# Output projection of a hybrid decoder layer by Strassen's scheme: seven block products in place of eight

## The edit

The output projection is cut into 2 x 2 blocks: tokens in halves of 256, output columns in halves of 512, channels in even and odd tiles. By Strassen's scheme (the form with 15 sums) seven block products take the place of eight. Their operands are block sums. Of the merged tiles, VectorE makes four sums for each pair of tiles (`sum_rows`), ScalarE rounds them, VectorE takes the low parts (`sum_rows_lo`); of an even tile only the first half of the tokens is still split by itself. Of the weights, VectorE makes four block differences t1 to t4 (`sum_out`), split as the blocks are. Block products that serve several results are added up in the PSUM banks, or copied out (`keep_first`) and added on VectorE (`rows_12`, `rows_22`). The residual rows of the input are loaded straight into the output buffer, and the two matmuls that added the last block's residual are gone. Of the normalisation, five of eight half rows go to ScalarE and GpSimd. The gate units gb2 and gb3 now all stand ahead of the up projections. The diff, cut to its core:

```diff
-     "gb0", "gb1", "up0", "gb2", "up1", "gb3", "up2", "up3"]
+     "gb0", "gb1", "gb2", "gb3", "up0", "up1", "up2", "up3"]
 NMAIN = len(UNITS)
-NOUT = 4
-NU = NMAIN + NOUT
+PAIRS = KT // 2
+HALF = SEQ // 2
+OUT_BLOCKS = ("b11", "b12", "b21", "b22")
+OUT_WEIGHTS = ("b11", "b21", "t1", "t2", "b22", "t3", "t4")
+OUT_ORDER = tuple((n, i) for n in range(len(OUT_WEIGHTS)) for i in range(2))
 COLUMNS = {"qa": 0, "fa": 512, "ia": 1024, "za": 1536, "qb": 2048, "kb": 2560, "vb": 3072, "zb": 3584,
...
+OUT_HI_AT = {110: (0, 0), 111: (0, 1), 118: (1, 0), 119: (1, 1), 121: (2, 0), 122: (2, 1)}
+OUT_LO_AT = {110: ((0, 0),), 111: ((0, 1),), 114: ((0, 2),), 115: ((0, 3),), 118: ((1, 0),), 119: ((1, 1),),
+         120: ((1, 2),), 121: ((1, 3),)}
+T1_AT = 116
+ON_POOL = ((0, 1), (0, 1), (1,), ())
...
+    def out_weights(n):
+        if n in (0, 5):
+            return x_hi[:, 0:PAIRS, :], x_lo[:, 0:PAIRS, :]
+        if n in (1, 6):
+            return x_hi[:, PAIRS:, :], x_lo[:, PAIRS:, :]
+        if n == 4:
+            return w_late[:, 0, :, :], w_late[:, 1, :, :]
+        u = UNITS.index({2: "up2", 3: "up3"}[n])
+        return by_pairs(w_hi[:, slot(u), :, :]), by_pairs(w_lo[:, slot(u), :, :])
...
+        u2, u3 = UNITS.index("up2"), UNITS.index("up3")
+        ring = {"b21": u2, "t4": u2, "b22": u3}
+        if name in ring:
+            return w_raw[:, ring[name] % 2, :].rearrange("p (j n) -> p j n", j=PAIRS)
+        return z_a[:] if name in ("b11", "t1", "t2") else z_b[:]
...
+        c = slice(i * P, i * P + P)
+        if name in ("b11", "b21", "t4"):
+            odd = {"b11": 0, "b21": 1, "t4": 1}[name]
+            c = slice(HALF + i * P, HALF + i * P + P) if name == "t4" else c
+            hi, lo = m_part(2 * j + odd)
+            return hi[:, c], lo[:, c]
+        k = {"t1": 0, "t2": 1, "t3": 2, "b22": 3}[name]
+        return s_part(s_hi, j)[:, k, c], s_part(s_lo, j)[:, k, c]
...
-            for t in range(TB):
-                bank = y_bank[half][t]
...
-                last_bank = (half, t) == (1, TB - 1)
-                if last_bank:
-                    pe.wait_ge(ax_lo_done, 1)
-                    nc.tensor.matmul(bank[:], id_r[:], ax_hi[:], start=True, stop=False)
...
+        for n, i in OUT_ORDER:
+            name = OUT_WEIGHTS[n]
+            bank, (b_hi, b_lo) = out_banks[name][i], out_weights(n)
+            first = name in ("b11", "t1", "t2", "t3")
+            if name == "b11":
+                pe.wait_ge(out_out[i], len(GROUPS) // 2 + 2)
+            elif name == "b21":
+                pe.wait_ge(first_kept, i + 1)
+            elif name == "t1":
+                pe.wait_ge(proj_out[i], NPROJ[NMAIN])
+            elif name in ("t2", "t3"):
+                pe.wait_ge(up_out[i + 2 * (name == "t3")], 2 * KT // 4)
+            elif name == "b22":
+                pe.wait_ge(pre_12, i + 1)
+            else:
+                pe.wait_ge(pre_21, i + 1)
+            for j in range(PAIRS):
+                if i == 0:
+                    if name in ("b11", "b21"):
+                        pe.wait_ge(m_lo_done, 2 * j + 1 + (name == "b21"))
+                    elif name == "t1":
+                        pe.wait_ge(s_lo_done, j + 1)
+                    wait_out_lo(pe, n, j + 1)
+                a_hi, a_lo = out_stationary(name, j, i)
+                nc.tensor.matmul(bank[:], a_hi, b_hi[:, j, :], start=first and j == 0, stop=False,
+                                 skip_group_check=True)
+                nc.tensor.matmul(bank[:], a_hi, b_lo[:, j, :], start=False, stop=False, skip_group_check=True)
+                mm = nc.tensor.matmul(bank[:], a_lo, b_hi[:, j, :], start=False, stop=j == PAIRS - 1,
+                                      skip_group_check=True)
+            mm.then_inc(y_full, 1)
...
         def round_merged(m):
             act.wait_ge(mix_done, m + 1)
-            nc.scalar.activation(m_hi[:, m, :], mix[:, m % 2, :], ACT.Copy).then_inc(m_hi_done, 1)
+            nc.scalar.activation(m_part(m)[0], mix[:, m % 2, m_columns(m)], ACT.Copy).then_inc(m_hi_done, 1)
+        def round_sums(j):
+            act.wait_ge(s_raw_done, 4 * (j + 1))
+            nc.scalar.activation(s_part(s_hi, j), s_raw[:], ACT.Copy).then_inc(s_hi_done, 1)
+        def split_out_hi(n, half):
+            name = OUT_WEIGHTS[n]
+            if half == 0:
+                wait_out_raw(act, name)
...
+            k = slice(2 * half, 2 * half + 2)
+            nc.scalar.activation(out_weights(n)[0][:, k, :], out_raw(name)[:, k, :], ACT.Copy).then_inc(out_hi, 1)
+        def keep_first(i):
+            wait_y_full(act, "b11", i)
+            nc.scalar.activation(first_sum[:, i, :], c11_bank[i][:], ACT.Copy).then_inc(first_kept, 1)
...
                 round_merged(m)
+                if m % 2:
+                    round_sums(m // 2)
         round_merged(KT - 1)
+        round_sums(PAIRS - 1)
         nc.scalar.preload_act_table_set("natural_log_exp_and_others")
-        split_hi(NMAIN + 3, 0)
-        split_hi(NMAIN + 3, 1)
-        act.wait_ge(m_lo_done, KT)
-        act.wait_ge(res_in[TB - 1], 16)
-        nc.scalar.activation(ax_hi[:], x_res[1][:, 1, 512:], ACT.Copy, scale=ALPHA).then_inc(ax_hi_done, 1)
+        for half in range(2):
+            split_out_hi(4, half)
+        for i in range(2):
+            keep_first(i)
+        for n in (3, 5, 6):
+            for half in range(2):
+                split_out_hi(n, half)
         for t in range(TB):
...
             dve.wait_ge(up_out[fb], m // 2 + 1)
             nc.vector.tensor_tensor(mx, mx, gb, ALU.add).then_inc(mix_done, 1)
             dve.wait_ge(m_hi_done, m + 1)
-            nc.vector.tensor_tensor(m_lo[:, m, :], mx, m_hi[:, m, :].bitcast(F32),
+            hi, lo = m_part(m)
+            nc.vector.tensor_tensor(lo, mix[:, m % 2, m_columns(m)], hi.bitcast(F32),
                                     ALU.subtract).then_inc(m_lo_done, 1)
...
+        def sum_rows(j):
+            if j:
+                dve.wait_ge(s_hi_done, j)
+                dve.wait_ge(s_lo_done, j)
+            even, odd = mix[:, 0, :], mix[:, 1, :]
+            n = 4 * j
+            nc.vector.tensor_tensor(s_raw[:, 0, :], even[:, HALF:], odd[:, HALF:], ALU.add).then_inc(s_raw_done, 1)
+            nc.vector.tensor_tensor(s_raw[:, 2, :], even[:, 0:HALF], even[:, HALF:],
+                                    ALU.subtract).then_inc(s_raw_done, 1)
+            dve.wait_ge(s_raw_done, n + 1)
+            nc.vector.tensor_tensor(s_raw[:, 1, :], s_raw[:, 0, :], even[:, 0:HALF],
+                                    ALU.subtract).then_inc(s_raw_done, 1)
+            dve.wait_ge(s_raw_done, n + 3)
+            nc.vector.tensor_tensor(s_raw[:, 3, :], odd[:, 0:HALF], s_raw[:, 1, :],
+                                    ALU.subtract).then_inc(s_raw_done, 1)
+        def sum_rows_lo(j):
+            dve.wait_ge(s_hi_done, j + 1)
+            nc.vector.tensor_tensor(s_part(s_lo, j), s_raw[:], s_part(s_hi, j).bitcast(F32),
+                                    ALU.subtract).then_inc(s_lo_done, 1)
+        def sum_out(name):
+            dst = out_raw(name)
+            if name == "t1":
+                wait_out_raw(dve, "b11")
+                wait_out_raw(dve, "b12")
+                wait_out_lo(dve, 0, 4)
+                a, b = out_raw("b12"), out_raw("b11")
+            elif name == "t2":
+                wait_out_raw(dve, "b22")
+                dve.wait_ge(out_lo_dve, 1)
+                a, b = out_raw("b22"), out_raw("t1")
+            elif name == "t3":
+                a, b = out_raw("b22"), out_raw("b12")
+            else:
+                wait_out_lo(dve, 1, 4)
+                dve.wait_ge(out_sum, 2)
+                a, b = out_raw("b21"), out_raw("t2")
+            nc.vector.tensor_tensor(dst, a, b, ALU.subtract).then_inc(out_sum, 1)
+        def first_sum_lo():
+            wait_out_hi(dve, 2, 1)
+            hi, lo = out_weights(2)
+            nc.vector.tensor_tensor(lo, out_raw("t1"), hi.bitcast(F32), ALU.subtract).then_inc(out_lo_dve, 1)
...
+        def rows_12(i):
+            wait_y_full(dve, "t2", i)
+            dve.wait_ge(first_kept, i + 1)
+            link(nc.vector.tensor_tensor(u_sum[:, i, :], m6_bank[i][:], first_sum[:, i, :], ALU.add))
+            link(nc.vector.tensor_tensor(v_sum[:, i, :], c12_bank[i][:], u_sum[:, i, :], ALU.add))
+            nc.vector.scalar_tensor_tensor(out=c12_bank[i][:], in0=y_sb[:, i, 512:], scalar=ALPHA,
+                                           in1=v_sum[:, i, :], op0=ALU.mult, op1=ALU.add).then_inc(pre_12, 1)
...
+        def rows_22(i):
+            t = 2 + i
+            wait_y_full(dve, "t3", i)
+            nc.vector.tensor_tensor(y_sb[:, t, 512:], c21_bank[i][:], y_sb[:, t, 512:], ALU.add).then_inc(dve_step, 1)
+            nc.vector.tensor_tensor(c21_bank[i][:], c21_bank[i][:], y_sb[:, t, 0:512], ALU.add).then_inc(pre_21, 1)
+            steps[0] += 1
+            dve.wait_ge(dve_step, steps[0])
+            row_stats(t, 1)
...
```

(179 more changed lines are left out.)

123 lines of the change are left out of this document (50 added, 73 removed).

## What the kernel has to compute

```python
proj = x @ w_in + b_in                      # 512 x 6728, split into qa, fa, ..., ga, gb
oa = rms_norm(hgrn2_mix(qa, fa, ia, lb))    # gated recurrence, 512 wide
ob = dsa_mix(qb, kb, vb, qi, ki, wi)        # top-k sparse attention, 512 wide
ua = (oa * silu(za)) @ w_up_a               # 512 x 1024
ub = (ob * silu(zb)) @ w_up_b               # 512 x 1024
merged = sigmoid(ga) * ua + sigmoid(gb) * ub
y = merged @ w_out                          # 512 x 1024 by 1024 x 1024
out = layer_norm(ALPHA * x + y, ln_g, ln_b)
```

## Where the time went without the edit

| | |
|---|---|
| median of 3 runs | 459.1 us (458.86 to 459.36) |
| span of the profiled execution | 456.8 us |
| TensorE busy (matmul) | 449.3 us, 98% |
| VectorE busy | 292.8 us, 64% |
| ScalarE busy | 224.0 us, 49% |
| GpSimd busy | 163.5 us, 36% |

### Profiler output for the unedited kernel

One profiled execution on the slowest core, in us unless ns is written; L12 is line 12 of the kernel. 1 busy time (PEld: TensorE's weight loads), 2 busy tenths in 40 slices (PEclk: granted clock), 3 DMA queues, 4 the chain that ended last, 5 costly groups with the idle time before them and its releaser, 6 DMA issues.

```text
span 456.8 us, 7678 instructions
## 1 busy us (share of the span) xinstructions
PE 449.3 (98%) x2972; PEld 367.7 (81%) x2972; DVE 292.8 (64%) x558; ACT 224.0 (49%) x380; POOL 163.5 (36%) x161
## 2 busy tenths in 40 slices
PE   9999999999999999999999999999999999999994
PEld 7778888888888788888888887887888888888883
DVE  4536589999999853346989994880643040663286
ACT  5735454263345745285777475735774415341000
POOL 0444442582259713581004000000064554984000
PEclk9999999999999999999999999999999999999999
DMA  8818212256023620205020322041034222374022
GB/s 264 293 27 295 72 69 93 92 160 209 0 93 100 179 93 1 93 1 168 18 95 1 95 93 93 1 127 61 1 125 151 93 93 93 116 253 183 0 92 93
DMA packets 17300, 47.74 MB, mean 105 GB/s; under 512 B 2504, under 2 KB 4336, under 8 KB 17264
## 3 DMA queue, kind: packets, MB, share of 16 engines
q1 hardware_dynamic: 17024, 47.05, 31.3%
q10 hardware_dynamic: 240, 0.20, 0.2%
HBM read 43.04 MB, written 2.11 MB: 99 GB/s over the span
## 4 chain that ended last, share of the span: by engine, by line
PE 98%; DVE 1%; issue 0%; POOL 0%; POOLq 0%
PE bank L520 27%; PE bank L521 26%; PE bank L522 26%; PE bank L681 2%; PE bank L666 2%; PE bank L764 2%; PE bank L717 2%; PE bank L657 1%; PE bank L656 1%; PE bank L646 1%; PE bank L645 1%; PE bank L808 1%; PE bank L568 1%; PE bank L563 1%; PE bank L564 1%; PE bank L750 1%
## 5 line engine op out<-in xcount | busy, mean ns | idle before, releaser
L1705 POOL TENSOR_TENSOR w_lo<-w_raw,w_hi 128x512 fp32r<-128x512 f32 x92 | 122.7, 1362 | 161.0 <-ACT w_hi L852 161.0
L520 PE MATMUL bank<-x_hi,w_hi 128*128 128x512 f32 x336 | 133.0, 396 | 0.0
L521 PE MATMUL bank<-x_lo,w_hi 128*128 128x512 f32 x336 | 131.1, 390 | 0.0
L522 PE MATMUL bank<-x_hi,w_lo 128*128 128x512 f32 x336 | 130.9, 390 | 0.0
L520 PEld LDWEIGHTS bank<-x_hi,w_hi 128*128 128x128 f32 x336 | 63.1, 188 | 13.8 <-issue 0.8
L522 PEld LDWEIGHTS bank<-x_hi,w_lo 128*128 128x128 f32 x336 | 63.1, 188 | 13.5
L521 PEld LDWEIGHTS bank<-x_lo,w_hi 128*128 128x128 f32 x336 | 63.1, 188 | 12.2
L852 ACT ACTIVATE w_hi<-w_raw 128x1024 fp32r<-128x1024 f32 (+2 forms) x67 | 66.6, 1014 | 10.2 <-PE bank L522 5.8
L941 ACT ACTIVATE prob<-prob,nmax 128x128 f32<-128x128 f32 (+3 forms) x32 | 17.7, 555 | 41.6 <-DVE nmax L1332 41.5
L1308 DVE MAX8 best<-score 128x8 f32<-128x256 f32 (+2 forms) x48 | 26.8, 559 | 1.0
L1320 DVE COPY prob_t<-bank 128x128 f32<-128x128 f32 (+3 forms) x32 | 14.2, 486 | 19.0 <-PE bank L666 18.9
(11 more groups left out here) (215 smaller groups left out, 757.6 us busy)
## 6 DMA issues: line engine op xcount, KB each, us to landing
w_raw<-in_w_units SPq DMA_DIRECT2D x66, 512.0 KB, 4.6
out<-y_sb SPq DMA_DIRECT2D x8, 256.0 KB, 2.0
x_raw_hi<-in_x_t SPq DMA_DIRECT2D x4, 256.0 KB, 4.6
x_raw_lo<-in_x_t SPq DMA_DIRECT2D x4, 256.0 KB, 5.8
t_turned<-t_row SPq DMA_DIRECT2D x1, 1024.0 KB, 9.7
q_hi_g<-q_hi_g SPq DMA_DIRECT2D x8, 128.0 KB, 3.8
x_res_hi<-in_x_tok SPq DMA_DIRECT2D x2, 512.0 KB, 5.3
x_res_lo<-in_x_tok SPq DMA_DIRECT2D x2, 512.0 KB, 6.8
```

Of the source, the lines that this page charges most:

```text
L520: nc.tensor.matmul(dst, a_hi, b_hi, start=first, stop=False)
L521: nc.tensor.matmul(dst, a_hi, b_lo, start=False, stop=False)
L522: return nc.tensor.matmul(dst, a_lo, b_hi, start=False, stop=last)
L1705: nc.gpsimd.tensor_tensor(split_target(u, kiwi_lo, x_lo, w_lo)[:, k, :], raw(u)[:, k, :], split_target(u, kiwi_hi, x_hi, w_hi)[:, k, :].bi ...
```

## Measured

The kernel now needs 3.7% more time.

The changed kernel takes 476.1 us (median; 475.88 to 476.38) against 459.2 us of the kernel before on the same chip: a ratio of 1.0368, with a 95% interval of 1.0356 to 1.0381. It is 17 us slower. The span of the profiled execution went from 456.8 to 474.2 us, by 17.4 us.

A forecast was written before the change was run, and what follows sets the result against it. The prediction took TensorE to bound the kernel, without a gap to the last matmul. Its sum was 459.1 - 5.9 (matmuls saved) + 12 (stall) = 465 us, range 459.5 to 471.

The forecast's parts named there:

- The saving: On TensorE's path: 24 of 192 matmuls and the two residual ones go, 26 x 0.227 = 5.9 us less.
- VectorE late at the end of the up stage: Where TensorE goes from up to output, VectorE was estimated some 6 to 7 us late.
- The volume of VectorE's work: Up stage: each 10.9 us must hold two merges (about 7.8), four sums (about 2), a low part (1.5 to 2).
- The chain to the second block product: Before b21: last merge, sums, rounding, table load, two weight copies and bank copy in series, 10.8 us.
- the stall that was predicted: TensorE before b21: 17 us of chain with lateness, b11 covering only 5.4, so about 12 us of waiting.
- The end behind the last matmul keeps its length: After the last matmul: about 6.5 us of normalising and storing stay, as block 3 is normalised as before.
- Late because ScalarE issues the copy late: Before b21: it writes the first product's bank and waits for its copy (0.6 us), which ScalarE issues late.

## Afterwards

### Why the prediction was right in its direction and wrong in its size

**The main cause.** Strassen's scheme saves 26 matmuls, about 5.9 us, on TensorE, and pays for it with element-wise work on the other engines, whose results TensorE waits for. The sums of the merged tiles, with their rounding on ScalarE and their low parts on VectorE, cost 13.3 us: with these left out, the kernel took 462.8 us instead of 476.1. GpSimd's new part of the normalisation costs 4.2 us: with that left out, 471.9 us. With both left out it took 456.9 us, 2.2 us under the 459.1 us of the kernel before measured beside it. The saving is real but small, and these two costs together hide it.

**The saving (predicted 5.9 us): right, as far as the runs show.** The matmuls kept their pitch of 0.227 us at full clock. With both extra amounts of work left out, TensorE ended 448.8 - 407.1 = 41.7 us after its first output matmul, against 44.1 before: 2.5 us less, which is about the 5.9 us saved less 3.3 us of gaps between matmuls that were left (three waits of 1.4, 0.8 and 0.5 us, and small gaps after them and elsewhere).

**VectorE late at the end of the up stage (predicted 6 to 7 us): right in size, and the sums are its cause.** The last merge began 6.3 us after the up projections ended. The sums of one pair of tiles took 4 x 0.41 us (one sum took 1.5 us once, with GpSimd at work), their low part 1.2 us, or 2.3 us with GpSimd at work. With the sums left out the last merge was 0.2 us late. The volume of VectorE's work, by which the prediction explained the lateness, is not all of it: before the weight difference t1 VectorE stood idle for 2.9 us, waiting for GpSimd, which was late because ScalarE had put the rounding of the first sums ahead of the next weights. With the sums left out ScalarE split these weights 3.8 us earlier (at 377.74 us in place of 381.55), and VectorE's wait was 1.3 us. How the cost divides between the volume and this chain, no run shows.

**The chain to the second block product (predicted 10.8 us, stall about 12 us): right in size, one wait missed.** From the last merge at 417.3 us over the sums, the rounding, the table load, the rounding of a weight block (b22) and the copy of the bank to the start of the second product (b21) at 427.2 passed 9.9 us. TensorE's waits for results were 2.4, 1.1 and 9.5 us (gaps between matmuls less the pitch): 13 us together. The last two, 10.6 us, are the stall that was predicted; the 2.4 us fell inside the up stage, where the prediction had none.

**The clock after a stall: left out of the sum.** After the gap of 2.7 us in the up stage nine matmuls stood 0.43 us apart, at the lower of the two levels; after the gap of 9.7 us eight stood 0.42 to 0.59 us apart. That cost 1.7 + 1.8 = 3.5 us that the prediction did not count. This is the timeline of TensorE in the changed kernel:

```profile
390.24 0.39 PE L635 MATMUL bank<-o_hi,w_lo 128*128 128x512 f32 x1
392.91 0.53 PE L633 MATMUL bank<-o_hi,w_hi 128*128 128x512 f32 x1 [2.28 <-DVE mix L1711]
393.25 0.63 PE L634 MATMUL bank<-o_lo,w_hi 128*128 128x512 f32 x1
393.67 0.63 PE L635 MATMUL bank<-o_hi,w_lo 128*128 128x512 f32 x1
...
396.66 0.39 PE L633 MATMUL bank<-o_hi,w_hi 128*128 128x512 f32 x1
396.89 0.40 PE L634 MATMUL bank<-o_lo,w_hi 128*128 128x512 f32 x1
```

In the windows, the granted clock averaged 0.96 over the up stage and 0.90 over the output products, where the kernel before had 1.00. The Trainium skill, page "TensorE: Matmul & The Clock Gate", section "What's actually happening", says that half rate is the state of an idle array and that activity releases it; the trace agrees, with a pitch of 0.43 us right after these two gaps and of 0.227 us again behind those matmuls.

**"The end behind the last matmul keeps its length": the step that failed.** It grew from 6.45 to 12.0 us. The prediction looked only at the last block, which VectorE normalises as before, and not at GpSimd, which shares in the normalising of five half rows. In the changed kernel GpSimd worked without a pause from 425.8 to 451.1 us on low parts, waited 5.0 us for the first half row, which VectorE's additions held up, and then worked from 456.1 to 470.5 us on ten normalising operations. VectorE's last operations with two inputs in SBUF took 1.2 to 1.75 us instead of 0.75 beside it. With GpSimd's normalising left out, the tail was 6.4 us and these operations took 0.75 us again. Together, 1 us more of waits, 3.5 us of slow clock, 5.5 us of tail and small rests are the 11 us between the predicted 465 us and the measured 476.

**"Late because ScalarE issues the copy late": true of the wait, but not its price.** With the two copies moved ahead on ScalarE, and nothing else, the kernel took 476.0 us, no gain: TensorE then waited 6.1 us for GpSimd's low parts of the weight difference t2, and 3.5 us for merged tiles. With t2 also split ahead of the weight block b22, as TensorE uses them, it took 472.5 us, 3.6 us less. A wait at the head of a chain is not its price when another engine's queue ends at nearly the same time.

**The order of the units: a side matter.** With the gate units back between the up projections the kernel took 473.9 us, 2.2 us less, and the last merge was still 6.9 us late.

What stays open: how much of the 13.3 us of the sums a better order of the work on ScalarE, VectorE and GpSimd could win back. No run takes away the 2.9 us wait ahead of t1 alone, the slowing of VectorE beside GpSimd alone, or the residual additions that held up the first rows.

### What to carry to other kernels

A scheme that trades matmuls for element-wise sums should be priced on the engines that make the sums, stage by stage: here 26 matmuls of 0.227 us were paid for with about 15 us more work on VectorE in each of two stages of 44 us. In such a sum, follow each engine's queue to the end of the kernel, also one that had room before: GpSimd, which before was busy for 36% of the span and idle at the end, ended last. Look too at what the new work pushes back on its own engine: the rounding of the first sums held up the next weights on ScalarE, and some 10 us later TensorE waited for a merge. Before moving one blocking operation ahead, look at what the waiting engine needs next, and when that is ready.

### What the runs showed of the hardware

VectorE and GpSimd slow each other down by kind of operand. In the changed kernel the same low part of the row sums took 2.31 us beside GpSimd and 1.22 us without it:

```profile
384.16 2.31 DVE L1741 TENSOR_TENSOR s_lo<-s_raw,s_hi_hi 128x1024 fp32r<-128x1024 f32 x1
413.98 1.22 DVE L1741 TENSOR_TENSOR s_lo<-s_raw,s_hi_lo 128x1024 fp32r<-128x1024 f32 x1
```

while the merge's product of a PSUM bank and an SBUF tile took 0.68 us both beside GpSimd (at 403.0 us) and without it (at 410.2 us). The Trainium skill, page "SBUF — State Buffer", section "Who interferes with whom", says that a VectorE instruction with two SBUF inputs contends with a GpSimd instruction that reads SBUF, and one with at most one SBUF input, outside the 2-port perf modes, does not; these rows agree. GpSimd pays too: of its ten normalising operations at the end of the changed kernel, six took 1.26 to 1.30 us and four, beside VectorE's last operations with two SBUF inputs, took 1.59 to 1.71 us.

The length of a gap alone did not decide on TensorE's clock: the gap of 2.67 us at 390 us halved it for nine matmuls in the profiled execution of the changed kernel, while a gap of 2.69 us at the same place in the run that only moved the two bank copies ahead, and one of 2.92 us later in it, left the pitch at 0.227 us.
